# A hybrid attention and mLSTM decoder step on eight cores: memory states stored in two transfers of long rows, two more places for w_out, an earlier row norm

## The chip, the cores and the metric

The kernel runs on the eight cores of one Trainium2 chip. Each core has TensorE (PE; its weight loads are PEld), VectorE (DVE), ScalarE (ACT), GpSimd (POOL), the queue processor SyncE (SP) and 16 DMA engines. All cores run the same program; nothing passes between them. The metric is the device time of the slowest core in microseconds (us), as the median of the runs.

## The reference

One inference step of one layer, for a prompt of 512 positions with 16 learned ones ahead of it, and for eight samples of four new positions each:

```python
qa, ka, va, u, vm, og, gi, gf = mixer_projections(xp, norm_mix, w_in, q_norm, k_norm)
a_p = prompt_attention(qa, ka, va, lam, slopes)          # 8 heads, two maps each, ALiBi
feats, conv_p = mlstm_features(u, vm, gi, gf, ...)       # conv, silu, q/k features, gates
h_p, (C_p, n_p, m_p) = prompt_mlstm(feats)               # 4 heads of 256, matrix memory
xp = finish_layer(xp, a_p, mlstm_output(h_p, og, ...), ..., w_out, norm_ffn, w_up, w_down)
```

The matrix memory at the end of a sequence is an output, as is its normaliser:

```python
C = w_c[..., None, None] * C0 + jnp.einsum("bhs,bshd,bshe->bhde", w_s, k, v)
n = w_c[..., None] * n0 + jnp.einsum("bhs,bshd->bhd", w_s, k)
```

and the layer is finished by

```python
a = (rms_norm(a_heads, attn_out_norm) * (1.0 - lam_init)).reshape(B, T, ATT_WIDTH)
x = x + jnp.concatenate([a, m_out], axis=-1) @ w_out     # 2048 x 2048
hf = rms_norm(x, norm_ffn) @ w_up                        # 2048 x 8192
return x + jnp.square(jax.nn.relu(hf)) @ w_down          # 8192 x 2048
```

The samples do the same from a paged cache and from a given state C0, n0.

## The kernel before

Each core finishes 64 rows of the prompt and the 4 rows of one sample (68 rows, `NO`), and computes keys, values and memory features for all positions that they need. It first runs w_in through (97 transfers of 512 KB), then the memory heads, and then w_out (32 transfers), w_up (128) and w_down (128). Every such transfer is a chunk of 128 partitions x 1024 float32 (`CH`). ACT copies a chunk to a leading part (`hi`, L1595), DVE takes the rest (`lo`, L1076), and PE multiplies three times (L97 to L99); a core's 68 rows are the stationary side, so a chunk of w_out, w_up or w_down is six matmuls of 512 columns.

**Places.** A chunk is loaded by SP (L410) to a place in SBUF. SP issues the transfers strictly in order and waits ahead of each until its place is free. Through w_in there are a few fixed places; for w_out more are added one after the other as the buffers of earlier stages fall free (`add_places`). What each first use waits for stands in `chunk` (L384 to L410): "keys" for the scores of all memory heads (`s_ready`), "queries" for the last head's values, "memory" for the last product of the memory states (`c_ready` 8), "weighted" for nothing more, "state" for all 16 state results (`c_made` 16), "gate" for the product with the output gate (`mixed` 2). A place that is kept (`kept` True) serves the rest of w_out, w_up and w_down in turn, each time after `lo_made` of the chunk that was there. 16 places are kept. In the kernel before, 30 of the 32 chunks of w_out have a first-use place, in the order: five old places, parts, two of scores, heads, four of keys, mask, queries, four of memory, four of weighted, six of state, gate. The first 15 of them need nothing later than `numbed` 4.

**Memory heads.** For each of four heads PE makes the scores (L939, L941), DVE adds a mask (`mask_scores`, L1457), ACT raises it (L1857), DVE multiplies (`decay_scores`, L1464), PE turns the result (L974) and multiplies by state and values (L980, L983), DVE divides (`head_out`). ACT runs its program in order, and has the square root for the attention rows' norm (`root_heads(0, VD, ainv)`: eight squares at L1844, one root at L1847) ahead of the second head's exponential. Square root and exponential need different tables, so a table load comes with each change.

**Memory states.** For eight pairs of head and half (n), PE makes two products of 128 x 257 (L1002, L1003), DVE copies the prompt's to `c_out` (L1523) and adds the decayed old state to the sample's (L1525), also in `c_out`. POOL, which also applies the norms and the gate to the rows (L549, L557, L562), stores each result by a transfer of its own: 16 transfers of 128 rows of 1028 bytes (`store_state`, L554).

Of the kernel before, what the change touches and what calls it, by code (L numbers as in the profile page):

```python
# [49 lines left out]
ME = MD + 1  # L50
# [51 lines left out]
def build(nc, a, o):  # L102
    with ExitStack() as ctx:
# [70 lines left out]
        def view(zone, at, *shape, rows=P):  # L174
            n = math.prod(shape)
            flat = zone[0:rows, at:at + n]
            if len(shape) == 1:
                return flat
            names = "abc"[:len(shape)]
            return flat.rearrange(f"p ({' '.join(names)}) -> p {' '.join(names)}", **dict(zip(names, shape)))  # L180
# [19 lines left out]

        kmT, kmw = view(zone_b, 0, HA, T), view(zone_b, HA * T, TILES, MW)
        at = HA * T + TILES * MW
        kms = view(zone_b, at, MW, rows=LAST)
        at += MW
        c0 = view(zone_b, at, HM * 2, ME)
# [14 lines left out]
        cmb = view(work, 2 * S + TILES * OWN, 2, OWN)  # L220
        qmT, junk = view(work, 0, HA, NO), view(work, 1056, 3, MD, rows=NO)
        squares = [zone[:, i * T:(i + 1) * T] for zone in (mixn, work) for i in range(3)]
        c_out = view(zone_a, 0, 4 * HM, ME)

        qsd = qsd_flat[:, 0:HA * R].rearrange("p (h r) -> p h r", r=R)
        qsd_diag = qsd_flat[:, :].rearrange("p (h x) -> p h x", x=R + 2 * NS)
# [80 lines left out]

        add_places("parts", [p_region[:, CH:2 * CH]], True)
        add_places("scores", [d_sc_all[:, 0:CH], d_sc_all[:, CH:2 * CH]], True)
        add_places("heads", [own_heads], True)  # L310
        last_of_keys = len(out_order) + 4
        add_places("keys", [view(zone_b, i * CH, CH) for i in range(4)], False, share=4)
        add_places("mask", [table_slot[:, :]], True)
        add_places("queries", [work[:, 0:CH]], True)
        add_places("memory", [view(zone_a, 4 * KC * NO + i * CH, CH) for i in range(4)], True)
        add_places("weighted", [view(zone_b, 2 * DM + i * CH, CH) for i in range(4)], False, share=2)
        add_places("state", [view(zone_b, 4 * DM + i * CH, CH) for i in range(6)], False, share=2)
        add_places("gate", [og_all[:, :]], True)

        def slot_number(i):  # L320
            if i < VM0:
# [60 lines left out]
        @block.sync  # L382
        def _(sp):
            def chunk(i):  # L384

                number = numbers[i]
                if previous[i] >= 0:
                    sp.wait_ge(lo_made, previous[i] + 1)
                elif number in first_of:
                    what = first_of[number]  # L390
                    if what == "parts":
                        sp.wait_ge(used, OUT_0)
                    elif what == "scores":
                        sp.wait_ge(feature, 2 * HM)
                    elif what == "heads":
                        sp.wait_ge(selected, 1)
                    elif what == "keys":
                        sp.wait_ge(s_ready, HM)
                    elif what == "mask":
                        sp.wait_ge(masked, 2 * HM)  # L400
                    elif what == "queries":
                        sp.wait_ge(numbed, HM)
                    elif what == "memory":
                        sp.wait_ge(c_ready, 2 * HM)
                    elif what == "state":
                        sp.wait_ge(c_made, 4 * HM)
                    elif what == "gate":
                        sp.wait_ge(mixed, 2)
                slot, arrived, _ = place(i)
                sp.dma_start(slot, chunk_source(i)).then_inc(arrived, 16)  # L410

            sp.dma_start(mix_gain[:, :], a["mix_gain"]).then_inc(gain_in, 16)
            for i in range(KC // XP):
                ks = slice(i * XP, (i + 1) * XP)
                sp.dma_start(xraw[:, ks, :], a["x_t"][:, ks, :]).then_inc(x_or_late_in[i], 16)
                if i == 0 or i == 3:
                    chunk(i // 3)
            sp.dma_start(pack[:, :], a["constants"]).then_inc(pack_in, 16)
            sp.dma_start(lqk[:, :, :], a["lambda_qk"]).then_inc(pack_in, 16)
            for i in range(2, RAW):  # L420
                chunk(i)
            for i in range(RAW, CHUNKS):
                if not is_page(i):
                    chunk(i)

        @block.gpsimd
        def _(pool):
# [120 lines left out]
            pool.wait_ge(m_inverted, 1)  # L548
            G.tensor_tensor(heads(arows, VD), heads(arows, VD), spread(ainv[:, :], VD), ALU.mult).then_inc(mixed, 1)  # L549

            def store_state(n):
                for which in range(2):
                    pool.wait_ge(c_made, 2 * n + which + 1)
                    pool.dma_start(o["c"][which, :, n, :], c_out[:, 2 * n + which, :]).then_inc(c_stored, 16)  # L554

            pool.wait_ge(m_inverted, 2)
            G.tensor_tensor(heads(hrows, MD), heads(hrows, MD), spread(hinv[:, :], MD), ALU.mult).then_inc(pool_step, 1)  # L557
            store_state(0)
            store_state(1)
            pool.wait_ge(pool_step, 5)  # L560
            pool.wait_ge(og_made, 1)
            G.tensor_tensor(hrows, hrows, og[:, :], ALU.mult).then_inc(mixed, 1)  # L562
            for n in range(2, 2 * HM):
                store_state(n)

            pool.wait_ge(lo_made, OUT_0 + last_of_keys)
            pool.dma_start(xo, a["x_own"]).then_inc(rows_in, 16)
            for half in range(2):
                pool.wait_ge(y_made, 2 * half + 2)
                pool.dma_start(o["y"][:, half * CH:(half + 1) * CH], x2[:, half * CH:(half + 1) * CH]).then_inc(stored, 16)  # L570
            pool.wait_ge(c_stored, 16 * 4 * HM)
            pool.wait_ge(stored, 16 * 7)

        @block.tensor
# [486 lines left out]
        def _(dve):  # L1061
# [444 lines left out]
            for s in range(HM + 1):  # L1506
                if 1 <= s < HM:
                    mask_scores(s)
                    decay_scores(s)
                if s == 1:  # L1510

                    dve.wait_ge(m_rooted, 1)
                    step(V.reciprocal(ainv[:, :], ainv[:, :]))
                    V.tensor_scalar(ainv[:, :], ainv[:, :], 1.0 - LAM_INIT, None, ALU.mult).then_inc(m_inverted, 1)
                if s:
                    head_out(s - 1)
            for i in range(2 * HM):
# [2 lines left out]
                dve.wait_ge(c_ready, i + 1)  # L1520
                for which in range(2):
                    if which == 0:
                        V.tensor_copy(c_out[:, 2 * i, :], b[0][:, 0:ME]).then_inc(c_made, 1)  # L1523
                    else:
                        V.scalar_tensor_tensor(c_out[:, 2 * i + 1, :], c0[:, i, :], wc_b[:, h:h + 1], b[1][:, 0:ME], ALU.mult,  # L1525
                                               ALU.add).then_inc(c_made, 1)
                if i == 2:

# [55 lines left out]
        def _(act):  # L1584
# [251 lines left out]
            def root_heads(first, e, inv):  # L1836
# [9 lines left out]
                act.wait_ge(m_squared, before + n_heads)  # L1846
                A(inv[:, :], inv[:, :], ACT.Sqrt, bias=eps[0:NO, :], scale=1.0 / e).then_inc(m_rooted, 1)  # L1847

            act.wait_ge(g_cols, 5)
            for h in range(HM):  # L1850
                if h == 1:
                    act.wait_ge(a_out, HA)
                    act.wait_ge(d_out, 2)
                    root_heads(0, VD, ainv)

                act.wait_ge(masked, 2 * h + 2)
                A(dec[:, h % 2, :], dec[:, h % 2, :], ACT.Exp, bias=own_cols[:, 0, h:h + 1]).then_inc(decayed, 1)  # L1857
                act.wait_ge(s_turned, h + 1)
# [17 lines left out]
            for r in range(2 * KC):  # L1876
                hi(OUT_0 + r + LATE_LEAD)
                if r == HEADS_TURN_AT:
                    for i, b in enumerate(bank[2:4]):
                        leading_rows(2 + i, mixT, b, memory_gain, 2 + i + 1, mix_turned, mix_hi)  # L1880
            act.wait_ge(c_stored, 16 * 4 * HM)
            leading_rows(0, x2T, sets[1][0], ffn_gain, 1, x_turned, x2_hi)

            def relu(g, n):
# [152 lines left out]
```

## Time and profile before

| | us |
|---|---|
| median of 3 runs | 1189.49 |
| the 3 runs | 1189.49, 1188.94, 1228.12 |
| profiled execution, all cores | 1187.28 |
| its span on the slowest core (core 1) | 1184.9 |
| spans of the eight cores | 1168.9 to 1184.9 |

| core 1 | busy us | share of the span |
|---|---|---|
| PE | 1104.9 | 93% |
| DVE | 773.3 | 65% |
| ACT | 601.9 | 51% |
| POOL | 159.2 | 13% |
| DMA | 249.06 MB moved | 210 GB/s in the mean |

The span runs from the first to the last instruction of a core. A DMA share of 1.00 in a stretch means that the 16 engines had packets in work all the time; the GB/s beside it say what they moved.

### The profile page before, as it was taken

Reading aid. Unit: us, or ns where it says so; the run is one execution under the profiler, and the core shown is the slowest. Engines: PE = TensorE matmul, PEld = TensorE weight load, DVE = VectorE, ACT = ScalarE, POOL = GpSimd, SP = SyncE. Lnnn points to the kernel's source line nnn. Section 1 sums busy time; section 2 is a strip of 40 time slices with the busy share of each in tenths; the row PEclk is TensorE's granted clock in tenths of the full one; section 3 lists DMA queues with packets and bytes.
Section 4 is the critical chain, followed back from the end, with each engine's and each line's share of the span. In section 5 each row is a group of like instructions: output and inputs, shape, how many; then the busy total and the mean of one; then the engine's idle time right before and its main releaser. Section 6 shows DMA issues by size and latency. Waiting matters only on the chain.

```text
span 1184.9 us, 16247 instructions; the slowest of 8 cores (1168.9 to 1184.9 us)
## 1 busy us (share of the span) xinstructions
PE 1104.9 (93%) x6562; PEld 838.9 (71%) x6562; DVE 773.3 (65%) x983; ACT 601.9 (51%) x791; POOL 159.2 (13%) x176
## 2 busy tenths in 40 slices
PE   5999989999899999999999899889999999999995
PEld 4999679998677999989998566455555545454442
DVE  4766684434672678655452446789888888787775
ACT  6432542323452444444343324678677777666663
POOL 3100012322321321133330012000000000000000
PEclk9899999999998999999999999999999999999998
DMA  8332564343662442445674139999999999999993
GB/s 269 105 108 90 162 210 124 128 135 125 175 183 81 133 142 74 123 162 197 189 244 135 54 123 134 339 333 336 325 335 339 329 333 333 323 341 333 328 342 134
DMA packets 69084, 249.06 MB, mean 210 GB/s; under 512 B 8786, under 2 KB 8865, under 8 KB 68686
## 3 DMA queue, kind: packets, MB, share of 16 engines
q1 hardware_dynamic: 56882, 206.81, 53.6%
q0 software_dynamic: 12128, 41.22, 12.8%
q8 instruction: 52, 0.85, 0.3%
q14 instruction: 22, 0.18, 0.1%
HBM read 244.53 MB, written 3.38 MB: 209 GB/s over the span
## 4 chain that ended last, share of the span: by engine, by line
PE 54%; DMA 30%; DVE 8%; ACT 4%; issue 2%; SPq 1%; POOL 1%; DVEq 0%; ACTq 0%; POOLq 0%
PE bank L97 12%; PE bank L98 12%; PE bank L99 12%; DMA w_raw<-in_w_down 6%; DMA p_region<-in_w_up 5%; DMA d_scores<-in_w_up 3%; DMA zone_a<-in_w_down 3%; DVE w_lo L1076 3%; PE bank L613 2%; DMA zone_b<-in_w_out 2%; DMA og<-in_w_down 2%; PE bank L1002 2%; DMA k_page<-in_w_up 2%; DMA core_table_and_rstd_rows<-in_w_down 2%; DMA d_scores<-in_w_down 2%
## 5 line engine op out<-in xcount | busy, mean ns | idle before, releaser
L97 PE MATMUL bank<-x_hi,w_lo 128*128 128x266 f32 (+1 forms) x992 | 293.5, 296 | 16.1 <-DVE x_lo L1081 11.1
L99 PE MATMUL bank<-x_hi,w_hi 128*128 128x266 f32 (+1 forms) x992 | 287.7, 290 | 0.0
L98 PE MATMUL bank<-x_lo,w_hi 128*128 128x266 f32 (+1 forms) x992 | 287.7, 290 | 0.0
L1076 DVE TENSOR_TENSOR w_lo<-w_raw,w_hi 128x1024 fp32r<-128x1024 f32 x157 | 192.4, 1230 | 82.3 <-ACT w_hi L1595 78.1
L1595 ACT ACTIVATE w_hi<-w_raw 128x1024 fp32r<-128x1024 f32 x157 | 164.9, 1056 | 122.6 <-PE bank L99 88.7
L97 PEld LDWEIGHTS bank<-x_hi,w_lo 128*128 128x128 f32 (+1 forms) x992 | 188.5, 190 | 18.9 <-DVE w_lo L1076 16.3
L98 PEld LDWEIGHTS bank<-x_lo,w_hi 128*128 128x128 f32 (+1 forms) x992 | 189.2, 191 | 1.1
L99 PEld LDWEIGHTS bank<-x_hi,w_hi 128*128 128x128 f32 (+1 forms) x992 | 188.4, 190 | 0.5
L97 PE MATMUL bank<-w_hi,h_t_lo 128*68 128x512 f32 x192 | 79.0, 412 | 8.7 <-DVE w_lo L1076 7.7
L97 PE MATMUL bank<-w_hi,x_t_lo 128*68 128x512 f32 x192 | 78.2, 407 | 6.1 <-DVE w_lo L1076 2.6
L98 PE MATMUL bank<-w_lo,x_t_hi 128*68 128x512 f32 x192 | 76.0, 396 | 0.0
L99 PE MATMUL bank<-w_hi,x_t_hi 128*68 128x512 f32 x192 | 75.9, 395 | 0.0
L99 PE MATMUL bank<-w_hi,h_t_hi 128*68 128x512 f32 x192 | 75.5, 393 | 0.0
L98 PE MATMUL bank<-w_lo,h_t_hi 128*68 128x512 f32 x192 | 75.4, 393 | 0.0
L1076 DVE TENSOR_TENSOR w_lo<-zone_a,w_hi 128x1024 fp32r<-128x1024 f32 x51 | 62.4, 1225 | 17.6 <-ACT w_hi L1595 16.4
L1595 ACT ACTIVATE w_hi<-zone_a 128x1024 fp32r<-128x1024 f32 x51 | 54.1, 1061 | 27.0 <-DMA zone_a<-in_w_down 10.9
L1674 ACT ACTIVATE kt_hi<-bank 128x512 fp32r<-128x512 f32 x64 | 34.7, 595 | 55.8 <-PE bank L613 54.1
L97 PEld LDWEIGHTS bank<-w_hi,h_t_lo 128*68 128x68 f32 x192 | 26.3, 137 | 50.5 <-DVE w_lo L1076 39.2
L459 POOL DMA_INDIRECT mix<-in_cache_k,page_idx x32 | 30.6, 957 | 217.4 <-DVE mix L1213 133.5
L570 POOL DMA_DIRECT2D out_y<-zone_b x2 | 1.1, 526 | 436.1 <-DVE zone_b L1581 436.1
L97 PEld LDWEIGHTS bank<-w_hi,x_t_lo 128*68 128x68 f32 x192 | 26.7, 139 | 36.4 <-DVE w_lo L1076 20.1
L1174 DVE TENSOR_TENSOR kt_lo_early<-bank,kt_hi 128x512 fp32r<-128x512 f32 x42 | 27.1, 686 | 36.2 <-ACT kt_hi L1674 36.2
(379 smaller groups left out, 2130.9 us busy)
## 6 DMA issues: line engine op xcount, KB each, us to landing
w_raw<-in_w_in SPq DMA_DIRECT2D x97, 512.0 KB, 4.6
w_raw<-in_w_up SPq DMA_DIRECT2D x32, 512.0 KB, 18.0
zone_a<-in_w_up SPq DMA_DIRECT2D x32, 512.0 KB, 18.8
w_raw<-in_w_down SPq DMA_DIRECT2D x32, 512.0 KB, 18.2
zone_a<-in_w_down SPq DMA_DIRECT2D x32, 512.0 KB, 19.0
p_region<-in_w_up SPq DMA_DIRECT2D x16, 512.0 KB, 19.3
d_scores<-in_w_up SPq DMA_DIRECT2D x16, 512.0 KB, 19.5
p_region<-in_w_down SPq DMA_DIRECT2D x16, 512.0 KB, 19.6
```

The lines of the kernel that those rows point to most:

```text
L97: nc.tensor.matmul(out, llo, rhi, start=first, stop=False)
L98: nc.tensor.matmul(out, lhi, rlo, start=False, stop=False)
L99: return nc.tensor.matmul(out, lhi, rhi, start=False, stop=last)
L459: pool.indirect_dma_start(out=slot, out_offset=None, in_=pages, in_offset=bass.IndirectOffsetOnAxis(ap=page_idx[:, which, page:page + 1], ...
L570: pool.dma_start(o["y"][:, half * CH:(half + 1) * CH], x2[:, half * CH:(half + 1) * CH]).then_inc(stored, 16)
L613: last = turn(b[:, h * P:(h + 1) * P], k_slots[u % KRING][:, i, h * VD:(h + 1) * VD], ident)
L1002: mm(b[0][:, 0:ME], kmw[0:ROWS[t], t, cs], vext[0:ROWS[t], t, h, :], start=(t == 0), stop=(t == 4))
L1076: V.tensor_tensor(low_part, place(i)[0], high.bitcast(F32), ALU.subtract).then_inc(lo_made, 1)
L1174: V.tensor_tensor(ktl(u)[:, :, ks], b[:, :].rearrange("p (h t) -> p h t", t=PAGE), kth[:, :, ks].bitcast(F32), ALU.subtract).then_inc(kt_l ...
L1595: A(high, slot, ACT.Copy).then_inc(hi_made, 1)
L1674: A(kth[:, :, i * PAGE:(i + 1) * PAGE], b[:, :].rearrange("p (h t) -> p h t", t=PAGE), ACT.Copy).then_inc(kt_hi, 1)
```

## The change

The prompt's state results go to a `c_out` of half the size, the sample's are written over the old state `c0`. Both are stored once, after all 16 results, by two transfers of 128 rows of 8224 bytes. In zone_a the half of `c_out` that is no longer used, with what lies behind it, becomes two places for w_out, "activated", from `feature` 16 on (memory features done). In zone_b the places are cut anew: "decays" (two, from `num_out` 8), "weighted" six instead of four, "state" two instead of six, the latter from `c_stored` 32 (both stores landed). "gate" moves ahead of "memory" in the order. That makes 32 first-use places, 20 of which need nothing later than `mixed` 2. 16 are kept, as before. ACT does the attention rows' root ahead of the first head's exponential, and DVE its reciprocal at step 0 instead of 1.

```diff
-        c_out = view(zone_a, 0, 4 * HM, ME)
+        c_out = view(zone_a, 0, 2 * HM, ME)
...
         add_places("scores", [d_sc_all[:, 0:CH], d_sc_all[:, CH:2 * CH]], True)
+        add_places("activated", [view(zone_a, 2 * HM * ME + i * CH, CH) for i in range(2)], False, share=2)
         add_places("heads", [own_heads], True)
...
         add_places("queries", [work[:, 0:CH]], True)
+        add_places("decays", [view(zone_b, STATE_AT + 2 * HM * ME + i * CH, CH) for i in range(2)], False, share=2)
+        add_places("gate", [og_all[:, :]], True)
         add_places("memory", [view(zone_a, 4 * KC * NO + i * CH, CH) for i in range(4)], True)
-        add_places("weighted", [view(zone_b, 2 * DM + i * CH, CH) for i in range(4)], False, share=2)
-        add_places("state", [view(zone_b, 4 * DM + i * CH, CH) for i in range(6)], False, share=2)
-        add_places("gate", [og_all[:, :]], True)
+        add_places("weighted", [view(zone_b, 2 * DM + i * CH, CH) for i in range(6)], False, share=3)
+        add_places("state", [view(zone_b, STATE_AT + i * CH, CH) for i in range(2)], False, share=2)
...
+                    elif what == "activated":
+                        sp.wait_ge(feature, 4 * HM)
...
+                    elif what == "decays":
+                        sp.wait_ge(num_out, 2 * HM)
                     elif what == "memory":
                         sp.wait_ge(c_ready, 2 * HM)
                     elif what == "state":
-                        sp.wait_ge(c_made, 4 * HM)
+                        sp.wait_ge(c_stored, 32)
...
-            def store_state(n):
-                for which in range(2):
-                    pool.wait_ge(c_made, 2 * n + which + 1)
-                    pool.dma_start(o["c"][which, :, n, :], c_out[:, 2 * n + which, :]).then_inc(c_stored, 16)
-
             pool.wait_ge(m_inverted, 2)
             G.tensor_tensor(heads(hrows, MD), heads(hrows, MD), spread(hinv[:, :], MD), ALU.mult).then_inc(pool_step, 1)
-            store_state(0)
-            store_state(1)
             pool.wait_ge(pool_step, 5)
             pool.wait_ge(og_made, 1)
             G.tensor_tensor(hrows, hrows, og[:, :], ALU.mult).then_inc(mixed, 1)
-            for n in range(2, 2 * HM):
-                store_state(n)
+            pool.wait_ge(c_made, 4 * HM)
+            pool.dma_start(o["c"][0], c_out).then_inc(c_stored, 16)
+            pool.dma_start(o["c"][1], c0).then_inc(c_stored, 16)
...
-                if s == 1:
+                if s == 0:
 
                     dve.wait_ge(m_rooted, 1)
                     step(V.reciprocal(ainv[:, :], ainv[:, :]))
...
-                        V.tensor_copy(c_out[:, 2 * i, :], b[0][:, 0:ME]).then_inc(c_made, 1)
+                        V.tensor_copy(c_out[:, i, :], b[0][:, 0:ME]).then_inc(c_made, 1)
                     else:
-                        V.scalar_tensor_tensor(c_out[:, 2 * i + 1, :], c0[:, i, :], wc_b[:, h:h + 1], b[1][:, 0:ME], ALU.mult,
+                        V.scalar_tensor_tensor(c0[:, i, :], c0[:, i, :], wc_b[:, h:h + 1], b[1][:, 0:ME], ALU.mult,
                                                ALU.add).then_inc(c_made, 1)
...
+            act.wait_ge(a_out, HA)
+            act.wait_ge(d_out, 2)
+            root_heads(0, VD, ainv)
             act.wait_ge(g_cols, 5)
             for h in range(HM):
-                if h == 1:
-                    act.wait_ge(a_out, HA)
-                    act.wait_ge(d_out, 2)
-                    root_heads(0, VD, ainv)
-
                 act.wait_ge(masked, 2 * h + 2)
...
-            act.wait_ge(c_stored, 16 * 4 * HM)
+            act.wait_ge(c_stored, 32)
             leading_rows(0, x2T, sets[1][0], ffn_gain, 1, x_turned, x2_hi)
```

## Rows read from the trace of the kernel before

**Rows 1.** Spans and granted TensorE clock of two of the cores.

```profile
core 1: 1184.9 us, clock 0.982
core 3: 1168.9 us, clock 0.986
```

**Rows 2.** Core 1 by stretch: length, busy of each engine, PEclk, DMA share, GB/s.

```profile
700.00:708.00 8.00, 8.00 (x39) 5.66 (x39) 1.94 (x6) 2.36 (x5) 2.23 (x2) 1.00 0.01 2
708.00:736.00 28.00, 27.05 (x121) 17.51 (x120) 17.50 (x26) 11.18 (x14) 10.54 (x17) 1.00 0.92 104
...
1160.00:1170.00 10.00, 9.29 (x40) 5.01 (x39) 8.48 (x7) 6.79 (x7) 0.00 (x0) 1.00 0.53 189
```

**Rows 3.** All DMA queues of core 1, 800 to 1100 us.

```profile
DMA packets 27395, 99.90 MB, mean 333 GB/s; under 512 B 3042, under 2 KB 3042, under 8 KB 27379
```

**Rows 4.** DVE's timeline (start us, us): chunks 0, 5, 17 and 37 of w_up.

```profile
767.02 1.23 DVE L1076 TENSOR_TENSOR w_lo<-w_raw,w_hi 128x1024 fp32r<-128x1024 f32 x1 [0.32 <-ACT w_hi L1595]
...
774.88 1.23 DVE L1076 TENSOR_TENSOR q_decode_parts<-p_region,kt_hi 128x1024 fp32r<-128x1024 f32 x1
...
796.68 1.22 DVE L1076 TENSOR_TENSOR q_decode_parts<-w_raw,kt_hi 128x1024 fp32r<-128x1024 f32 x1
...
823.07 1.23 DVE L1076 TENSOR_TENSOR q_decode_parts<-p_region,kt_hi 128x1024 fp32r<-128x1024 f32 x1 [0.16 <-ACT kt_hi L1595]
```

**Rows 5.** Queues of POOL (q0) and SP (q1), 704 to 738 us: packets, MB, share of 16 engines.

```profile
q0 software_dynamic: 766, 2.11, 58.2%
q1 hardware_dynamic: 344, 1.28, 23.0%
```

**Rows 6.** Timeline, 687 to 744 us: some of SP's transfers.

```profile
687.25 2.94 SPq L410 DMA_DIRECT2D zone_b<-in_w_out  x4
...
695.31 0.33 SPq L410 DMA_DIRECT2D work<-in_w_out  x1
...
719.73 2.74 SPq L410 DMA_DIRECT2D zone_a<-in_w_out  x4
...
742.56 1.00 SPq L410 DMA_DIRECT2D og<-in_w_out  x1
```

**Rows 7.** The chain of waits: start us, us, engine and line.

```profile
665.33 1.98 PE bank L939 x8
...
669.35 2.33 ACT work L1844 x16
...
671.70 1.28 ACT L1847
...
672.99 0.30 ACT a_inv L1847
...
676.20 3.36 PE bank L939 x8
...
684.24 1.94 PE bank L939 x8
```

**Rows 8.** Timeline, 656 to 672 us: three rows of ACT and PE.

```profile
656.42 1.07 ACT L1834 ACTIVATE mix<-bank 4x512 f32<-4x512 f32 x2 [4.56 <-PE bank L948]
...
661.85 1.28 ACT L1857 ACT_TABLE_LOAD   x1 [4.37 <-DVE zone_b L1457]
...
669.52 2.47 PE L983 MATMUL bank<-zone_a,zone_b 128*68 128x257 f32 x10
```

**Rows 9.** POOL's queue, 634 to 646 us: loads of w_qm and c0, 8 KB rows.

```profile
q0 software_dynamic: 288, 2.10, 56.6%
```

**Rows 10.** POOL's queue, 1172 to 1180 us: the stores of y, 4 KB rows.

```profile
q0 software_dynamic: 192, 0.56, 23.5%
```

**Rows 11.** Core 1 by stretch, around SP's issue at 687.25 us.

```profile
688.00:692.00 4.00, 3.42 (x19) 1.84 (x18) 1.84 (x6) 1.32 (x5) 0.00 (x0) 1.00 0.54 172
```

**Rows 12.** Core 3 by stretch, columns as in rows 2.

```profile
708.00:736.00 28.00, 27.05 (x123) 16.48 (x122) 21.78 (x24) 17.55 (x20) 2.83 (x6) 1.00 0.97 254
```

**Rows 13.** POOL's queue on core 1, 718 to 724 us.

```profile
q0 software_dynamic: 162, 0.44, 93.2%
```

More of the change, by code:

```diff
@@ L202, in build @@
         at = HA * T + TILES * MW
+        STATE_AT = at + MW
         kms = view(zone_b, at, MW, rows=LAST)
@@ L570, in _ @@
                 pool.dma_start(o["y"][:, half * CH:(half + 1) * CH], x2[:, half * CH:(half + 1) * CH]).then_inc(stored, 16)
-            pool.wait_ge(c_stored, 16 * 4 * HM)
+            pool.wait_ge(c_stored, 32)
             pool.wait_ge(stored, 16 * 7)
```

## Prediction

> **What bounds the kernel now.** I began with the spans: core 1 is the longest at 1184.9 us and core 3 is 16 us shorter at nearly the same clock [rows 1], so the same program loses time on one core that it doesn't lose on another. Next came the stages, of which the reader is to look at the last two columns [rows 2]. From 736 us on the DMA engines are busy all the time at 333 GB/s (100 MB in 300 us [rows 3]), until about 1165 us, since the stretch from 1160 us has a share of 0.53. A chunk of 0.524 MB takes 1.575 us of that. DVE, which has to split each chunk, needs less where data is there: chunks 17 to 37 of w_up are 26.4 us apart, 1.32 us each [rows 4]. So the last 430 us go at the DMA's pace and cover what PE, ACT and DVE do. The end is set by when that stream starts and by how many bytes are left then.
>
> Ahead of the stream the DMA wastes time in two ways. It has nothing to do (0.01 from 700 to 708 us), because SP waits, in order, for the memory states. And from 708 to 736 us it is 0.92 busy but moves 104 GB/s only [rows 2]. POOL's 16 stores are on their way then: their queue holds 58.2% of 34 us, or 19.8 us of all engines, for 2.11 MB, while SP's takes 7.8 us for 1.28 MB that would need 3.8 at full pace [rows 5]. The stores and what they slow cost 19.8 + 4.0 = 23.8 us.
>
> **A check of that account.** By 708 us 15 chunks of w_out are loaded (those up to "queries", issued at 695 [rows 6]). 17 + 256 = 273 are left, 143.1 MB, with 2.1 MB of stores and 0.56 MB of x_own: 145.8 MB. 2.9 MB move before 736 (28 x 104 [rows 2]); the other 142.9 take 429.1 us at 333 GB/s, so the stream ends at 1165.1, as the rows have it. The last 19.8 us of the span are landing, last chunks and the store of y; the change leaves them alone. Written as work from 708 us: 429.8 (chunks) + 1.7 (x_own) + 23.8 (stores) + 1.8 idle = 457.1.
>
> **Norm ahead of the exponentials.** Before, ACT's eight squares, a table load, the root (2.33, 1.28, 0.30 us) and a second load (1.28) stand between the first and the second head's scores, and PE waits [rows 7, 8]. From one head's scores to the next it is 10.9 us there, and 8.0 for the next. Without them PE is held only by its own product, which ends at about 671.9 [rows 8]: 4.3 us sooner than 676.2. The scores at 676.2 also take 3.36 us instead of 1.96, just after PE stood idle; that goes too, 1.4 us more. Of the 5.7 I take 5.6; it is 4.3 if those matmuls stay slow. The squares move to where ACT is idle: its copy ends at 657.5 and its next work, a table load, begins at 661.85 [rows 8], and 2.3 + 1.3 + 0.3 = 3.9 us fit in 4.3. The load before the first exponential is paid already. If they outgrew the gap, each microsecond would fall on the path of all heads. DVE's two short operations fall in its wait for the second head's scores; POOL's product with the attention norm comes earlier and delays nobody. So `c_ready` 8, which SP got at 719.7 [rows 6], comes at 714.1.
>
> **Places.** "activated" is free when the memory features are done, before 656 us, "decays" after the last head (691 with the shift), and "gate" when POOL has applied the gate, at about 705 (no stores' issues stand between its products any more); before, "gate" was issued at 742.6 [rows 6]. All five chunks fall in stretches where the DMA has idle time. 20 chunks instead of 15 are in place ahead of the stream: 5 x 1.575 = 7.9 us. Moving "gate" ahead of "memory" puts all of SP's queue behind `mixed` 2, 9 us before `c_ready` 8 is due, so it costs nothing; if POOL were later than that, each microsecond would hold the stream.
>
> **Stores.** Both are issued at about 715, after the sixteenth result; behind them on POOL is only x_own, wanted 20 us later. They lose the gap of 708 to 719 in which a part of them ran, and fall wholly in the stream. Their price is not in the trace. Nearest rows: two loads with rows of the same length took 56.6% of 12 us, 6.8 us, for 2.10 MB [rows 9]; the store of y in 4 KB rows moved 0.56 MB in 23.5% of 8 us [rows 10], 298 GB/s, which makes 7.1 us for 2.1 MB. From below, nothing, if writing runs beside reading; from above, 23.8 as now. I take 6.8, since both long-row rows agree and one of them is a store.
>
> The Trainium skill ("DMA: Bandwidth & Descriptors", Specifications and Why small descriptors are slow) speaks against this: it has rows of 512 B and more at line rate, and a fixed cost of about 3 cycles a packet beside one for each 32 bytes. Estimated from that page, rows of 1028 bytes lose 9% and rows of 8 KB 1%, so longer rows would save half a microsecond. The result that this rule gives is the first rival below. The row of today's stores, 19.8 us for 2.11 MB, disagrees with it by a factor of three.
>
> SP now waits for both stores to land before the last two chunks of w_out, and all of w_up is behind that. When it begins to wait it has just issued 10 chunks, 15.8 us of DMA work beside the 6.8 of the stores. Even if every load went first, the stores would land at about 739 and the DMA would idle for the 2 to 3 us of a new issue. If they share or go first, they land by 730 and nothing is lost. I take 0, at most 3. ACT waits for the same count before x2's rows, at about 757: covered.
>
> **What is late next.** w_out would end at PE's pace, at about 760, 11 us sooner than now, and the places must come back in time. DVE's first chunk of w_up, at 767.0 before [rows 4], falls at about 756; the chunk that reuses its place is due at 769. From chunk 5 to 17 DVE needs 1.82 us each (21.8 us for 12 [rows 4], with residual and rows of x2 between), which eats 3 of those 13 us; later chunks win them back. Chunks 0 to 37 take 56 us, the other 218 at 1.32 with 20 us for the hidden rows 308: DVE could be through by 1120, against 1147 for the DMA. Still DMA-bound.
>
> **The sum.** SP issued at 687.25, and the share of 0.54 in 688 to 692 [rows 11] says that packets ran from 689.8 on: 2.6 us. The stream thus starts at 716.7. Left are 268 chunks, 140.5 MB, 421.9 us; x_own 1.7; stores 6.8: 430.4, so the end is at 1147.1 instead of 1165.1, 18.0 us less. By parts: norm 5.6, places 7.9, stores 17.0 saved less 12.5 for the lost gap, 4.5. The span becomes 1166.9, the profiled execution's 1187.28 becomes 1169.3; the median stands 2.2 above it, so 1171.5 us, 1.5% less. About 2%, 23.8 us, is what a measurement of this kernel can tell from no change.
>
> **Rivals.**
> A. Row length isn't what makes the stores slow, but that all cores write at once. For it: core 3, which comes first, moved 254 GB/s in the same stretch with the same rows [rows 12], and lost far less [rows 1]. Against it: the 4 KB rows ran well, though with cores out of step. The stores cost 23.8 again: 1171.5 + 17.0 = 1188.5. Chance 0.13. Between it and the forecast lies a partial cure, 12 to 17 us for the stores, 1177 to 1182: 0.13.
> B. The stores cost 0 to 3 us, because writing runs beside reading: 1164.7 to 1167.7. For it: the pace of 333 GB/s is one of reads, and no row shows that writes count in it. Against it: no row shows a stretch where more is moved. Chance 0.14.
> C. Slower than before. Two transfers of 1 MB on all cores at the same moment go at the rate of the worst stretch of today, 0.44 MB in 6 us with the engines 93% in use [rows 13], 73 GB/s: 28.8 us, with the loads starved meanwhile. That is 22.0 more than forecast, 1193.5. It turns slower than before when the stores cost more than 6.8 + 18.0 = 24.8. Chance 0.03.
> D. The change doesn't do what it says: ten chunks behind `c_ready` aren't enough cover, or places come back late, and SP's wait leaves a gap of 3 to 10 us: 1174.5 to 1181.5. The margins above speak against it. Chance 0.07.
> Forecast (1167.7 to 1174.5): 0.50.
>
> The likeliest gives 1171.5. A range from 1163 to 1182 leaves out A and C, 0.16, and little else. Over 2% faster means below 1165.7, a third of B and faults of the forecast's other terms: 0.15. Over 2% slower means above 1213: 0.02. Within 2%: 0.83.
>
> **What would show it.** In the changed profile: the scores of the second and third head 6.6 us apart; "memory" issued at about 714, with 20 chunks of w_out issued before it; from 717 on a DMA share of 1.0 at over 300 GB/s, with 7 us of it for POOL's 2.1 MB; both stores landed by 730 and SP's first transfer of w_up soon after; no gap in the stream, and its end at 1147. I'd be wrong if the stretch of 717 to 740 still moved 100 to 150 GB/s (A), if the share fell below 1 between 735 and 800 (D), or if PE or ACT rather than the DMA ended the idle times after 900 us.

## The result, and the profile after

| | before | after |
|---|---|---|
| median, us | 1190.99 (4 runs) | 1176.52 (1176.11 to 1179.90, 4 runs) |
| ratio, 95% interval | | 0.989 [0.986, 0.992] |
| the same pair on a second chip | 1183.58 (19 runs) | 1168.66 (4 runs), 0.987 [0.984, 0.990] |
| and on a third | 1186.46 (9 runs) | 1171.23 (4 runs), 0.988 [0.985, 0.991] |
| profiled execution, us | 1187.28 | 1179.90 |
| its longest span | 1184.9 (core 1) | 1177.8 (core 3) |

The change gives 13 to 15 us, 1.1 to 1.3%, where 18 were forecast. In some executions, whatever the kernel, a die runs at a lower clock (one among the runs of each of the three medians of before, 1228 to 1252 us); the ratios leave these out, as does what is said of single runs below.

Spans and mean granted clock in the kernel after, to be read against [rows 1]:

```profile
core 1: 1172.5 us, clock 0.985
core 2: 1176.9 us, clock 0.960
core 3: 1177.8 us, clock 0.961
core 4: 1170.2 us, clock 0.987
```

Cores 2 and 3 had a lower clock from about 712 to 900 us and are the longest; so I follow core 1, which is 12.4 us shorter than it was. 7.7 of them lie ahead of the stream: "memory" is issued at 712.0 instead of 719.7 (5.7 in the mean of the cores, as the table of experiments shows). Its stages, columns as in [rows 2]:

```profile
700.00:712.00 12.00, 11.96 (x48) 8.33 (x48) 4.08 (x11) 0.00 (x0) 2.34 (x1) 1.00 0.14 44
712.00:740.00 28.00, 27.09 (x124) 16.48 (x125) 23.95 (x25) 20.08 (x23) 1.69 (x3) 1.00 0.95 301
740.00:760.00 20.00, 18.22 (x82) 10.77 (x80) 17.98 (x16) 13.79 (x13) 0.00 (x0) 1.00 0.99 326
760.00:800.00 40.00, 37.82 (x167) 22.58 (x166) 33.40 (x45) 31.58 (x45) 0.00 (x0) 0.96 1.00 330
```

The stretch that moved 104 GB/s with its engines 0.92 busy [rows 2] now moves 301; in the same 28 us, 712 to 740, the kernel before moved 132 on this core. The queues from 712 to 734 us (packets, MB, share of 16 engines), where [rows 5] had 19.8 us for the same bytes:

```profile
q1 hardware_dynamic: 1248, 4.58, 69.8%
q0 software_dynamic: 288, 2.11, 24.0%
```

24.0% of 22 us is 5.3 us for 2.11 MB, in 288 packets instead of 766. The head loop, for [rows 7 and 8] (start us, us):

```profile
657.93 1.28 ACT L1848 ACT_TABLE_LOAD   x1
659.22 0.30 ACT L1848 ACTIVATE a_inv<-a_inv,constants 68x8 f32<-68x8 f32 x1
659.74 1.28 ACT L1856 ACT_TABLE_LOAD   x1 [0.21 <-DVE zone_b L1458]
...
663.22 1.98 PE L940 MATMUL bank<-zone_b,work 128*68 128x266 f32 x8 [0.92 <-DVE zone_b L1465]
...
669.81 2.01 PE L940 MATMUL bank<-zone_b,work 128*68 128x266 f32 x8
...
676.42 2.01 PE L940 MATMUL bank<-zone_b,work 128*68 128x266 f32 x8
```

The root is done 0.2 us before the mask that the exponential's table load follows, and the scores come every 6.6 us. The transfers, for [rows 6]:

```profile
702.37 0.33 SPq L417 DMA_DIRECT2D og<-in_w_out  x1
711.99 1.75 SPq L417 DMA_DIRECT2D zone_a<-in_w_out  x4
713.78 15.42 SPq L417 DMA_DIRECT2D zone_b<-in_w_out  x8
729.25 2.70 SPq L417 DMA_DIRECT2D w_raw<-in_w_up  x4
```

"gate" goes out 9.6 us before "memory" and holds nothing up. The eight zone_b transfers end with the two that waited for the stores; SP's waits show how long that was, and how the stream fills the time:

```profile
SPq L417 <- DMA out_c<-zone_b: 10.6, 1, 10.6
```

It ended at 728.4, when the second store landed, while the share stayed at 0.95 in a stretch whose first microsecond had hardly a packet yet (0.71 from 712 to 716). One number is off: from 800 to 1100 us all cores moved less than in [rows 3], here core 1:

```profile
DMA packets 27032, 98.59 MB, mean 329 GB/s; under 512 B 3002, under 2 KB 3002, under 8 KB 27014
```

Over 430 us those 1.2% are 5 us. The stream ended at about 1151 us, not at 1147.

### The profile page after: what moved, and what is told of

It is laid out like the page before. It is cut to its first block, busy times and chain, and to the rows that moved or that the text cites. A ratio compares the mean times of both kernels' runs of the same rounds, so it can differ in the third digit from the quotient of the medians.

```text
span 1177.8 us, 16232 instructions; the slowest of 8 cores (1164.5 to 1177.8 us)
## 1 busy us (share of the span) xinstructions
PE 1109.1 (94%) x6562; PEld 851.3 (72%) x6562; DVE 773.0 (66%) x983; ACT 601.9 (51%) x790; POOL 153.2 (13%) x162
## 3 DMA queue, kind: packets, MB, share of 16 engines
q0 software_dynamic: 11648, 41.22, 12.7%
## 4 chain that ended last, share of the span: by engine, by line
PE 72%; DMA 17%; DVE 5%; issue 2%; ACT 2%; SPq 1%; POOL 1%; DVEq 0%; ACTq 0%; POOLq 0%
PE bank L97 18%; PE bank L99 18%; PE bank L98 18%; DMA zone_a<-in_w_down 7%; DMA w_raw<-in_w_down 3%; PE bank L614 2%; DMA w_raw<-in_w_in 2%; DMA d_scores<-in_w_down 2%; PE bank L1003 2%; DMA p_region<-in_w_down 2%; DMA work<-in_w_down 2%; DVE w_lo L1077 1%; PE bank L630 1%; PE bank L890 1%; PE bank L894 1%
## 5 line engine op out<-in xcount | busy, mean ns | idle before, releaser
L97 PE MATMUL bank<-x_hi,w_lo 128*128 128x266 f32 (+1 forms) x992 | 291.8, 294 | 16.9 <-DVE x_lo L1082 12.7
L98 PE MATMUL bank<-w_lo,x_t_hi 128*68 128x512 f32 x192 | 80.3, 418 | 0.0
L99 PE MATMUL bank<-w_hi,x_t_hi 128*68 128x512 f32 x192 | 80.2, 418 | 0.0
L1077 DVE TENSOR_TENSOR w_lo<-zone_a,w_hi 128x1024 fp32r<-128x1024 f32 x53 | 64.9, 1225 | 17.1 <-ACT w_hi L1596 15.9
L1077 DVE TENSOR_TENSOR w_lo<-p_region,w_hi 128x1024 fp32r<-128x1024 f32 x34 | 41.6, 1223 | 7.2 <-ACT w_hi L1596 6.3
```

The source lines that it names most:

```text
L97: nc.tensor.matmul(out, llo, rhi, start=first, stop=False)
L98: nc.tensor.matmul(out, lhi, rlo, start=False, stop=False)
L99: return nc.tensor.matmul(out, lhi, rhi, start=False, stop=last)
L1077: V.tensor_tensor(low_part, place(i)[0], high.bitcast(F32), ALU.subtract).then_inc(lo_made, 1)
```

## The experiments

For each profile I also took, on every core, the time from SP's issue of "memory" (`c_ready` 8) to the end of the span, and its mean over the cores; "the rest" below. It leaves out the heads and how the cores' clocks are set against each other. The kernels after the first two rows ran on three further chips, each beside the kernel before; A is the second chip of the table above and C the third. In the diffs the counts of `c_stored` that SP, POOL and ACT wait for change to match, and are not shown.

| kernel | ratio to before, 95% | issue of "memory", us | the rest, us |
|---|---|---|---|
| before, first profile | | 716.9 | 461.1 |
| after, first profile | 0.989 [0.986, 0.992] | 711.2 | 461.0 |
| before again (chip A) | 1.001 [0.998, 1.004] | 716.0 | 460.6 |
| norm alone (A) | 0.9956, 2 runs, no interval | 710.6 | 461.3 |
| stores alone (A) | 0.9999 [0.9985, 1.0014] | 715.8 | 461.9 |
| after again (A) | 0.987 [0.984, 0.990] | 709.4 | 453.5 |
| short rows, late (B) | 0.9971 [0.9954, 0.9988] | 710.4 | 464.5 |
| no stores (B) | 0.9876 [0.9848, 0.9903] | 710.6 | 452.1 |
| no places behind the stores (B) | 0.9882 [0.9856, 0.9908] | 711.2 | 453.8 |
| stores in halves (B) | 0.9854 [0.9822, 0.9887] | 710.7 | 450.9 |
| short rows, early (C) | 0.9908 [0.9877, 0.9939] | 711.0 | 457.9 |
| prompt's states three times (C) | 0.9939 [0.9918, 0.9960] | 710.6 | 463.9 |
| after, third (C) | 0.9881 [0.9852, 0.9910] | 710.5 | 455.2 |
| stores in halves again (C) | 0.9849 [0.9821, 0.9877] | 711.1 | 451.7 |

**Is the slower stream the change's doing?** The kernel before, unchanged:

> The kernel before, unchanged, for its trace on the chip on which the kernel after is profiled too. First theory (the stream of weights sets the end, and its pace is the chip's own and differs a little from chip to chip): here the DMA moves as much from 800 to 1100 us as in the kernel after beside it, to 0.3%. Rival (the change itself slows the stream, by other places or by cores more nearly in step): 333 GB/s here against 329 in the kernel after, as in the two first profiles. Time against the runs of before: ratio 1.00.

and the kernel after beside it:

> The kernel after, unchanged, beside the kernel before on the same chip. First theory: 18 us less than the kernel before if both streams have one pace (ratio 0.985), of which norm 5.6, stores 4.5, places 7.9. Rival (the change slows the stream by 1.3%, 5.5 us): ratio 0.989 to 0.990, and 329 GB/s against 333 in the kernel before.

From 800 to 1100 us, core 0 of before again and of after again, one fence each:

```profile
DMA packets 27375, 99.84 MB, mean 333 GB/s; under 512 B 3040, under 2 KB 3040, under 8 KB 27357
```

```profile
DMA packets 27341, 99.73 MB, mean 332 GB/s; under 512 B 3034, under 2 KB 3034, under 8 KB 27324
```

They agree to 0.1%, and the ratio of the pair is 0.987: the rival, a stream slowed by the change, falls. Within a single execution of norm alone, core 3 moved 330 GB/s and core 7 334:

```profile
DMA packets 27153, 99.04 MB, mean 330 GB/s; under 512 B 3014, under 2 KB 3014, under 8 KB 27136
...
DMA packets 27438, 100.07 MB, mean 334 GB/s; under 512 B 3048, under 2 KB 3048, under 8 KB 27420
```

So a pace 1% off belongs to an execution and its cores, and the 461.0 us of the first profile of after hold 5 us of it; the other 2.5 us between it and the 453.5 of after again are open. But at one pace 18 us were expected too, and 14.9 came: something else is smaller than forecast. On chip A the rest fell by 7.1 us, where the forecast has 12.4 (places 7.9, stores 4.5).

**Norm alone.** The two hunks of ACT and DVE, on the kernel before:

```diff
+            act.wait_ge(a_out, HA)
+            act.wait_ge(d_out, 2)
+            root_heads(0, VD, ainv)
             act.wait_ge(g_cols, 5)
             for h in range(HM):
-                if h == 1:
-                    act.wait_ge(a_out, HA)
-                    act.wait_ge(d_out, 2)
-                    root_heads(0, VD, ainv)
...
-                if s == 1:
+                if s == 0:
```

> The kernel before with the attention rows' root ahead of the first head's exponential, and nothing else. First theory: the path to the last memory state is 5.6 us shorter, stores and stream move with it as a whole, so 5.6 us less (ratio 0.9953), and the scores of the second and third head are 6.6 us apart. Rival (the stores' queue, not the states, sets when the stream gets going): 2 us or less, ratio above 0.998.

1178.01 and 1178.74 us were the two runs of it that count, 5.2 us under the 1183.58 of before; two runs give no interval. The scores were 6.6 us apart (the rows are those of after), "memory" went out 5.4 us earlier, and the rest stayed. The whole of it reaches the end, as far as two runs can show it. In before again the same place looked as in [rows 7], with the slow scores and PE's wait:

```profile
663.74 1.98 PE L939 MATMUL bank<-zone_b,work 128*68 128x266 f32 x8 [0.92 <-DVE zone_b L1464]
674.60 3.46 PE L939 MATMUL bank<-zone_b,work 128*68 128x266 f32 x8 [4.21 <-DVE zone_b L1464]
```

Why they are slow stands in PEclk, the clock granted to PE. Core 1 of the first profile of before, around its slow scores at 676.20 us:

```profile
672.00:674.00 2.00, 0.00 (x0) 0.00 (x0) 0.00 (x0) 1.97 (x3) 0.00 (x0) 1.00 0.00 0
674.00:676.00 2.00, 0.00 (x0) 0.00 (x0) 0.62 (x2) 1.33 (x2) 0.00 (x0) 0.89 0.00 0
676.00:678.00 2.00, 1.80 (x4) 1.01 (x5) 1.90 (x6) 0.00 (x0) 1.46 (x1) 0.50 0.00 0
678.00:680.00 2.00, 2.00 (x8) 0.97 (x7) 1.11 (x4) 0.00 (x0) 0.43 (x1) 0.76 0.00 0
```

PE did nothing from 672 to 676 us, and then ran at 0.50 of its clock, 1.2 instead of 2.4 GHz. In the kernel after the clock stays at 1.00 from 656 to 672 us, with waits of 0.9 us.

**Stores alone.** On the kernel before, with c_out at full size:

```diff
-            store_state(0)
-            store_state(1)
...
-            for n in range(2, 2 * HM):
-                store_state(n)
+            pool.wait_ge(c_made, 4 * HM)
+            for which in range(2):
+                pool.dma_start(o["c"][which], c_out[:, 2 * HM * which:2 * HM * (which + 1), :]).then_inc(c_stored, 16)
```

> The kernel before with the 16 stores of 1028-byte rows replaced by two of 8224-byte rows after the last state; c_out, the places and SP's waits as before. First theory: POOL's queue needs about 6.5 us of all engines for 2.1 MB instead of 19.8, but all of it in the stream, which then starts at 722: 4.5 us less (ratio 0.9962). Rival (all cores writing at once is what is slow): 20 us or more for the 2.1 MB, and 12 us more than before (ratio 1.010).

Neither: the bytes got as cheap as the first theory said, and the time didn't move. POOL's queue on core 1 from 700 to 750 us (0.56 MB of it is x_own, 1.7 us), in before again and then in stores alone:

```profile
q0 software_dynamic: 864, 2.66, 28.7%
```

```profile
q0 software_dynamic: 384, 2.66, 16.6%
```

That is 12.7 us and 6.6 us for the 2.1 MB; over the eight cores 11.9 and 6.1 in the mean. The forecast had 19.8 for the old stores. It was read on core 1 of the first profile, where by the same reckoning they took about 20 us, on other cores of that execution 9 to 21, 14.5 in the mean. On chip A they took 9.8 to 13.1 in before again and up to 19.7 in norm alone, which stores as before does. Core 1 was the slowest core and its stores were among the worst, and I took its price for the kernel's. With 11.9 the saving is some 6 us and what the loads lose beside it, and the lost gap ahead of the stream eats it: in before again 1.58 of the 2.11 MB on core 1 had moved by 720 us, before the loads of the stream (its "memory" went out at 718.2), and in stores alone all of it falls in the stream. (x_own by itself took 2.1 us in no stores below, so all these prices may be 0.4 us too high.)

**Is it the rows?** The kernel after with 16 short stores, all after the last state:

```diff
-            pool.dma_start(o["c"][0], c_out).then_inc(c_stored, 16)
-            pool.dma_start(o["c"][1], c0).then_inc(c_stored, 16)
+            for n in range(2 * HM):
+                for which, x in enumerate((c_out, c0)):
+                    pool.dma_start(o["c"][which, :, n, :], x[:, n, :]).then_inc(c_stored, 16)
```

> The kernel after, but with 16 stores of 128 rows of 1028 bytes, all issued after the last state. First theory (the length of the rows is what made the stores dear): POOL's queue takes 12 to 20 us of all engines for the 2.1 MB instead of 6, and slows the loads beside it by some 4, so 10 to 17 us more than the kernel after (ratio to before 0.995 to 1.002). Rival (the stores are cheap in the kernel after because they are queued among the loads of the stream, whatever their rows): within 2 us of it, ratio 0.987 to 0.989.

11.0 us more in the rest than after again (10.7 more than the kernel without places behind the stores, on the same chip), and 0.9971 against 0.987: the short stores stay dear when they are queued among the loads, so the rival falls. The engines' time for POOL's queue rises only from 6.1 to 10.7 us (700 to 760 us), where 12 to 20 were expected. The remainder is mostly what loads lose beside short writes, and shows only in the GB/s. Core 4 in the stretches from 712 and from 740 us, in short rows late, then in after again:

```profile
712.00:740.00 28.00, 28.00 (x117) 17.00 (x116) 21.58 (x22) 19.09 (x21) 9.04 (x17) 0.85 1.01 203
740.00:760.00 20.00, 17.74 (x63) 10.03 (x62) 11.42 (x10) 10.16 (x11) 0.00 (x0) 0.76 0.86 235
```

```profile
712.00:740.00 28.00, 27.05 (x124) 16.29 (x123) 23.68 (x24) 20.01 (x22) 1.69 (x3) 1.00 0.86 258
740.00:760.00 20.00, 18.23 (x80) 10.66 (x79) 17.89 (x16) 13.85 (x14) 0.00 (x0) 1.00 1.00 339
```

Over the eight cores the first stretch moves 210 GB/s against 301 and the second 290 against 339: (91 x 28 + 49 x 20) / 333 = 10.6 us, of which the 40 us behind them give 0.7 back (336 against 330). That is near the 11.0.

Two things bound this reading. The short stores land late, and SP waits for them; core 4 again, short rows late, then after again:

```profile
SPq L417 <- DMA out_c<-zone_b: 32.2, 1, 32.2
```

```profile
SPq L417 <- DMA out_c<-zone_b: 11.6, 1, 11.6
```

Over the cores it is 25 to 35 us against 11 to 12, more than the chunks behind "memory" cover: a share of 0.86 over 20 us is 2.8 us without work on core 4, and the mean share of 0.96 is 0.8 us. And there are 16 transfers instead of 2, so the length of the rows isn't separated from their number. Four transfers of 4112-byte rows, below, cost as little as two of 8224 (6.3 and 5.9 us against 6.1).

**The old stores with the new places.** The same 16 stores in the kernel after, but each as soon as its state is made (`store_state` as before, from c_out and c0):

> The kernel after, but with 16 stores of 1028-byte rows, each issued as soon as its state is made, as in the kernel before: places and norm with the old stores. First theory (norm 5.6 and places 7.9 make the whole gain on an ordinary execution, since the old stores cost some 12 us of all engines, part of it in the gap ahead of the stream): within 3 us of the kernel after, ratio to before 0.986 to 0.990. Rival (the long rows are worth what the forecast gave them or more): 5 us or more above the kernel after, ratio 0.991 or more.

0.9908 against 0.9881 for the kernel after on the same chip, 3.6 us between the medians (1174.85 and 1171.23) and 2.7 in the rest. That lies between the two theories (within 3 us, 5 us or more), nearer to the first, and the interval of the ratio [0.9877, 0.9939] holds both. Norm and places make 10.9 of the kernel after's 14.1 us (0.92% and 1.19% of 1186.5), which leaves about 5.7 for the places, and 3.2 for the stores on top of them. Each ratio is known to 0.003, 3.5 us, so both are rough.

**Does SP's wait for the stores cost?** The kernel after without its last two places, so the last two chunks of w_out wait only for DVE:

```diff
-        add_places("state", [view(zone_b, STATE_AT + i * CH, CH) for i in range(2)], False, share=2)
```

> The kernel after without the two places that wait for the stores: the last two chunks of w_out go to kept places that DVE has freed, so SP never waits for the stores. First theory: the ten chunks behind the last product cover the wait, so the time of the kernel after within 1 us (ratio to before 0.986 to 0.988). Rival (SP's wait leaves the DMA without work): 2 to 4 us less, ratio 0.983 to 0.985.

0.9882, and the rest 453.8 (six cores; in the profiled execution the other two had a clock of 0.94 and issued "memory" only at 732). The wait of 10.6 us is free, as forecast.

**What are the stores' bytes worth now?** First without them (the prompt's and the samples' memory states and normalisers are not written):

```diff
-            pool.dma_start(o["c"][0], c_out).then_inc(c_stored, 16)
-            pool.dma_start(o["c"][1], c0).then_inc(c_stored, 16)
...
-                        sp.wait_ge(c_stored, 32)
+                        sp.wait_ge(c_made, 4 * HM)
```

> The kernel after without the two stores of the states and without the waits for them; SP's last two first-use places wait for the sixteenth state result instead. The memory states and normalisers are not written. First theory: only the 2.1 MB are saved, 6.3 us of the stream at 333 GB/s, and SP's wait has cost nothing: 6 to 7 us less than the kernel after (ratio to before 0.981 to 0.982). Rival (the wait for the stores, or slower loads beside them, cost as well): 9 us or more less, ratio under 0.980.

Neither. 6.1 us of DMA work are gone, and the ratio is 0.9876, that of the kernel after (0.987 and 0.988 on chips A and C, 0.9882 without the two places on this one); the rest is 1.7 us shorter than in the kernel without the two places beside it. Core 0 of no stores, 760 to 776 us:

```profile
760.00:764.00 4.00, 1.91 (x8) 1.02 (x6) 3.32 (x8) 1.89 (x5) 0.00 (x0) 0.83 1.02 401
764.00:768.00 4.00, 4.00 (x17) 2.37 (x16) 1.28 (x2) 2.21 (x3) 0.00 (x0) 0.74 0.67 257
768.00:772.00 4.00, 4.00 (x22) 2.51 (x21) 4.00 (x7) 3.82 (x11) 0.00 (x0) 1.00 0.51 166
772.00:776.00 4.00, 4.00 (x22) 2.50 (x21) 4.00 (x12) 3.62 (x8) 0.00 (x0) 1.00 0.96 320
```

The DMA lacks 3.3 us of work from 764 to 772. The same core of after again has it busy there:

```profile
764.00:768.00 4.00, 4.00 (x22) 2.51 (x21) 3.90 (x7) 3.82 (x12) 0.00 (x0) 1.00 0.98 345
768.00:772.00 4.00, 4.00 (x22) 2.47 (x21) 4.00 (x11) 3.69 (x7) 0.00 (x0) 1.00 1.02 343
```

What it waits for stands in DVE's and SP's timeline of no stores:

```profile
758.87 2.47 DVE L1542 TENSOR_TENSOR zone_b<-bank,zone_b 68x512 f32<-68x512 f32 x4
...
762.09 1.23 DVE L1074 TENSOR_TENSOR q_decode_parts<-w_raw,kt_hi 128x1024 fp32r<-128x1024 f32 x1
...
765.83 1.23 DVE L1074 TENSOR_TENSOR w_lo<-k_page,w_hi 128x1024 fp32r<-128x1024 f32 x1 [2.51 <-ACT w_hi L1593]
...
767.09 0.33 SPq L417 DMA_DIRECT2D k_page<-in_w_up  x1
```

SP issues the k_page chunk the moment DVE has emptied that place. DVE got to it late: residual, rows of x2, then 2.5 us for ACT, which waits for PE to use a split buffer. PE had stood idle for about half of 760 to 764, and its granted clock is 0.74 from 764 to 768: a matmul takes up to 0.63 us there instead of 0.40. All 16 kept places are full, and the DMA runs dry. Over the cores the share from 760 to 800 us is 0.88 to 0.93, 3 to 5 us.

Then with more of them. The prompt's states stored again twice, one after the other, behind the first pair:

```diff
             pool.dma_start(o["c"][1], c0).then_inc(c_stored, 16)
+            pool.wait_ge(c_stored, 32)
+            pool.dma_start(o["c"][0], c_out).then_inc(c_stored, 16)
...
+            pool.wait_ge(c_stored, 48)
+            pool.dma_start(o["c"][0], c_out).then_inc(c_stored, 16)
```

> The kernel after with the prompt's states stored three times, the second after both first stores have landed, the third after the second: 2.1 MB more in long rows, inside the stream, with nobody waiting for them but POOL's end and its issue of x_own. The theory that the DMA's stream sets the end as it stands: 6 to 7 us more than the kernel after (ratio to before 0.992 to 0.993). Rival (since leaving 2.1 MB out gained nothing, the return of places sets the end, and the bytes are free): 2 us more or less, ratio 0.986 to 0.989.

8.0 us more by the medians (1179.20 against 1171.23), 8.7 in the rest, for 6.3 us of bytes at the stream's pace. Its stream from 800 to 1100 us was also 0.4% slower (330.4 against 331.6 GB/s), which is 1.6 us over its length. So it is lopsided: 2.1 MB more cost their full price, 2.1 MB less gain almost nothing.

**Using the idle stretch ahead of the stream.** Halves of both stores, the first two after the first eight results:

```diff
-            pool.wait_ge(c_made, 4 * HM)
-            pool.dma_start(o["c"][0], c_out).then_inc(c_stored, 16)
-            pool.dma_start(o["c"][1], c0).then_inc(c_stored, 16)
+            for lo, up in ((0, HM), (HM, 2 * HM)):
+                pool.wait_ge(c_made, 2 * up)
+                for which, x in enumerate((c_out, c0)):
+                    pool.dma_start(o["c"][which, :, lo:up, :], x[:, lo:up, :]).then_inc(c_stored, 16)
```

> The kernel after with four stores of 4112-byte rows instead of two of 8224: the first four states of both kinds after c_made 8, the rest after c_made 16. First theory: half of the 2.1 MB moves while the DMA has nothing to do ahead of SP's issue of memory, so 3.2 us leave the stream (ratio to before 0.984 to 0.985). Rival (rows of 4 KB cost more than rows of 8 KB, or the early half delays the first chunks of the stream): 1 us or less, ratio 0.986 to 0.988.

> The kernel after, unchanged, as the measure for the three beside it. Ratio to before 0.987 again, by 0.003.

> The kernel after with four stores of 4112-byte rows, the first two after c_made 8, once more beside the kernel after on the same chip. First theory (3.2 us of stores moved to where the DMA is idle, of which the return of places at the start of w_up lets pass some 2): 2 to 3 us less than the kernel after, ratio to before 0.985. Rival (nothing passes, as with the stores left out): the kernel after within 1 us.

0.9854, then 0.9849 beside 0.9881 for the kernel after on the same chip, medians 1168.38 and 1171.23. Core 1 from 704 to 712 us, in the halves again and in after, third:

```profile
704.00:712.00 8.00, 8.00 (x33) 5.64 (x33) 2.38 (x6) 0.00 (x0) 1.66 (x3) 1.00 0.67 197
```

```profile
704.00:712.00 8.00, 7.40 (x30) 4.86 (x28) 2.20 (x6) 0.00 (x0) 0.00 (x0) 1.00 0.11 45
```

A megabyte of states moves where the DMA was idle. 2.9 us less by the medians, 3.5 in the rest, for the 3.2 expected at first and the 2 to 3 expected of the second run. The intervals of the two ratios overlap ([0.9821, 0.9877] and [0.9852, 0.9910]); but the slowest run of the halves, 1169.10, is faster than the fastest of the kernel after, 1170.78. It is the fastest version here.

## Why the prediction held, and where it didn't

**What bounds.** Held. The DMA stream from `c_ready` 8 on sets the end, and bytes added to it show in full. Rival A (the stores stay as dear with long rows) is out: 5.3 us for 2.11 MB in the kernel after, 6.1 in the mean of after again. B (they are nearly free) is out by the third storing, C (slower) with A. Of D, the part about SP's wait is out for the kernel after; in short rows late, where the wait is 25 to 35 us, it left 0.8 us without work.

**Norm.** 5.6 forecast, 5.2 by the runs of norm alone, 5.4 in the issue of "memory", and the scores 6.6 us apart as said. The slow scores behind PE's idle time were part of it: the clock of 0.50 is gone with the wait.

**Stores.** Here a term of the sum was mis-sized: the step is "the stores and what they slow cost 19.8 + 4.0 = 23.8 us". The mechanism was right, and the new price too (6.8 forecast, 6.1 measured). But the old price varies from 9 to 21 us with core and execution, 11.9 in the mean of before again, and I had read it on the slowest core of one. The forecast gave the long rows 4.5 us net of the lost gap; alone they gave nothing (0.9999 [0.9985, 1.0014]), on top of the places some 3 us. The Trainium skill has transfers of 512 bytes and more at line rate ("DMA: Bandwidth & Descriptors", Specifications). These stores don't bear that out: with 1028-byte rows they cost 11 us more than with 8224-byte rows at the same moment.

**Places.** 7.9 forecast, about 5.7 by difference (short rows early, less the norm). No kernel had the places alone, norm alone has two runs, and each ratio is known to 3.5 us, so 7.9 isn't excluded, and where 2 us would have gone is open. SP's wait for the stores isn't it: in short rows early it took 4.2 to 10.2 us, in after, third 9.1 to 12.1.

**What is late next.** This failed, though little time hung on it yet. I had places coming back with 10 us and more to spare. With the stores left out the stream was only 6 us ahead of where it is, and the DMA ran dry for 3 to 5 us at the start of w_up. I had reckoned DVE's pace from chunk 5 on, and overlooked that chunks 3 and 4 sit behind the residual, x2's rows and a split buffer that PE still holds. The kernel after itself isn't far from that edge. In its first profile core 3, at a lower clock, moves less there; below it the same core of after again:

```profile
760.00:800.00 40.00, 36.36 (x142) 21.79 (x141) 30.48 (x43) 27.12 (x40) 0.00 (x0) 0.76 0.99 303
```

```profile
760.00:800.00 40.00, 40.00 (x163) 24.25 (x162) 30.87 (x38) 29.70 (x40) 0.00 (x0) 0.83 1.00 330
```

303 GB/s instead of 330, 1.1 MB less, 3.2 us, on the core that was the longest. But its DMA share is still 0.99, so its engines hardly ran dry; from 772 us SP hands out most chunks one at a time, as DVE frees their places. That this is what lowered the GB/s is argued only, and by after again a clock of 0.83 alone doesn't do it.

**Total.** 18.0 forecast; 14.9, 15.2 by medians on two chips (ratios 0.987 and 0.988), and 13.1 by the first ratio. Norm 5.2, places 5.7, stores 3.2 make 14.1. (The last two are differences, so that they add up to the 14.1 of chip C shows nothing.) All of it is less than 2%, as the forecast had it. The median of 1176.5 is in the range, but above the band of 1167.7 to 1174.5 that the forecast gave itself. It fell where D was expected, and not by D's mechanism: the stores saved less than forecast, and 5 us of the profiled execution are the slower stream, which no step foresaw. That it stayed in the range owes something to the range's width. Between the chips the kernel before itself stands at 1183.6 to 1191.0, which no step of the forecast could tell.

## What to carry to other kernels

When one execution's slowest core is the one that an effect hit hardest, read the effect's price on all cores before putting it in a sum; the slowest core is chosen by it. When a DMA stream sets the end, count what moves in idle stretches ahead of it, and write with long rows; but check after each gain which place, returned by which engine, comes due next, since leaving work out can then be worth nothing while adding it costs in full. The missing bytes in a stretch priced the short rows to about 1 us; the share of the queue that carried them caught less than half.

## What the runs showed of the hardware

- Stores of 128 rows of 1028 bytes went in packets of 2.75 KB (766 for 2.11 MB), those of 8224-byte rows in 288 packets. The first took 8.6 to 21 us of all engines for 2.1 MB, varying by core and execution, the second 5.3 to 7.
- Loads beside the short stores slowed as well: in short rows late the two stretches from 712 to 760 us lost 10.6 us of bytes against after again, of which POOL's queue accounts for 4.6 and engines without work for 0.8.
- The pace of a saturated stream differed by 1.4% between executions (328.5 to 333.3 GB/s in the mean of the cores, first profiles of after and before) and by 1.2% between cores of one (330 to 334, norm alone), 5 to 6 us in this kernel.
- PE's eight score matmuls took 3.4 to 3.8 us instead of 2.0 after 4.2 us of waiting, on every core of both profiles of the kernel before; the granted clock was 0.50 then (1.2 GHz, core 1, 676 to 678 us). Without the wait they took 2.0 on every core of every profile with the earlier norm.
